# Residual loads issued one by one between the branch weights, up weights and embeddings held back, second branch's scratch copy written in the first tile

## The diff under test

The copy of the second branch's weights `wb` is made in tile 0 instead of tile 1, so that tile 1 reads the copy. The four loads of the residual (512 KB each) follow `wb0` to `wb3` one by one instead of standing together behind `wb1`. The first up weight `wug0` may be issued after `wo3` instead of `wo1`. The load of the embeddings `pbf`, and in tile 0 that of `wpp`, come after `wug5` in the middle of the B stage instead of after `wo2`. The scheduler's byte count of the load of x goes from 1 to 1.5 MB; the transfer is the same.

```diff
-            st = 0 if key[:4] in ("win2", "win3", "win4", "win5") or key[:2] == "wo" else (
-                1 if key[:4] in ("win6", "wug0", "wug1") or key[:2] in ("wa", "wb", "wu", "wp") and key[:3] != "wuv" else 2)
+            st = 0 if key[:4] in ("win2", "win3", "win4", "win5") or key[:2] in ("wo", "wb") else (
+                1 if key[:4] in ("win6", "wug0", "wug1") or key[:2] in ("wa", "wu", "wp") and key[:3] != "wuv" else 2)
@@ load_x
-                    in_=xT[t, :, h * 2048:(h + 1) * 2048].rearrange("p (k t) -> p k t", t=TT)), 1 << 20, after)
+                    in_=xT[t, :, h * 2048:(h + 1) * 2048].rearrange("p (k t) -> p k t", t=TT)), 3 << 19, after)
@@ r_stage
             for i in range(4):
                 fw.dma("sp", s_r[i], [], R[2 * i:2 * i + 2], lambda e, i=i, t=t: e.dma_start(
-                    out=resid[...], in_=xT[...]), 1 << 19, (gates["wb1", t],))
+                    out=resid[...], in_=xT[...]), 1 << 19, (gates[f"wb{i}", t],))
@@ b_stage
-            fw.dma("pool", s_p, [], [PB], lambda e, t=t: e.dma_start(out=pbf[...], in_=pT[t]), 1 << 19, (gates["wo2", t],))
-            if t == 0:
-                fw.dma("pool", s_wpp, [], [WPP], lambda e: e.dma_start(out=wpp[...], in_=w_pp), 1 << 20, (gates["wo2", t],))
...
-                        sg = wload(WB, f"wug{fc // 2}", w_up[fc // 2], SLOT, t, (gates["wo1", t],) if fc == 0 else ())
+                        sg = wload(WB, f"wug{fc // 2}", w_up[fc // 2], SLOT, t, (gates["wo3", t],) if fc == 0 else ())
...
+            fw.dma("pool", s_p, [], [PB], lambda e, t=t: e.dma_start(out=pbf[...], in_=pT[t]), 1 << 19, (gates["wug5", t],))
+            if t == 0:
+                fw.dma("pool", s_wpp, [], [WPP], lambda e: e.dma_start(out=wpp[...], in_=w_pp), 1 << 20, (gates["wug5", t],))
             for dp in range(4):
                 sp_ = wload(WB, f"wpg{dp}", w_pg[dp], SLOT, t)
```

More of the change, by code:

```diff
@@ L839, in r_stage @@
                 fw.dma("sp", s_r[i], [], R[2 * i:2 * i + 2], lambda e, i=i, t=t: e.dma_start(
-                    out=resid[:, 2 * i:2 * i + 2, :].rearrange("p k t -> p (k t)"), in_=xT[t, :, i * 1024:(i + 1) * 1024]), 1 << 19, (gates["wb1", t],))
+                    out=resid[:, 2 * i:2 * i + 2, :].rearrange("p k t -> p (k t)"), in_=xT[t, :, i * 1024:(i + 1) * 1024]), 1 << 19, (gates[f"wb{i}", t],))
             for dp in range(4):
@@ L864, in b_stage @@
             xbf, XB = xbfs[t % 2], XBs[t % 2]
-            fw.dma("pool", s_p, [], [PB], lambda e, t=t: e.dma_start(
-                out=pbf[:].rearrange("p k t -> p (k t)"), in_=pT[t]), 1 << 19, (gates["wo2", t],))
-            if t == 0:
-                fw.dma("pool", s_wpp, [], [WPP], lambda e: e.dma_start(out=wpp[:].rearrange("p k c -> p (k c)"), in_=w_pp), 1 << 20,
-                       (gates["wo2", t],))
             fcs = list(range(FC))
@@ L898, in b_stage @@
                         out=arena[:, fc, :], in0=v.ap[:], in1=ac, op=ALU.mult))
+            fw.dma("pool", s_p, [], [PB], lambda e, t=t: e.dma_start(
+                out=pbf[:].rearrange("p k t -> p (k t)"), in_=pT[t]), 1 << 19, (gates["wug5", t],))
+            if t == 0:
+                fw.dma("pool", s_wpp, [], [WPP], lambda e: e.dma_start(out=wpp[:].rearrange("p k c -> p (k c)"), in_=w_pp), 1 << 20,
+                       (gates["wug5", t],))
             for dp in range(4):
```

## The program it belongs to

```python
h = x @ w_in                              # 1024 x 8192: u, v, q, f, i, og, gA, gB
y_a = sgu_mixer(gelu(u), gelu(v), ...)    # spatial gate in blocks of 128 positions
y_b = hgrn2_mixer(q, f_pre, i_in, og, lb, g_norm)   # gated recurrence, chunks of 64
merged = (sigmoid(g_a) * (y_a @ w_branch[0])
          + sigmoid(g_b) * (y_b @ w_branch[1]))
x = layer_norm(ALPHA * x + merged @ w_out, ln1_g, ln1_b)
ffn = conv_ffn(x, w_up, conv_w, conv_b, w_down)     # w_up 1024 x 5632, w_down 2816 x 1024
ple = sigmoid(x @ ple_w_gate) * (p @ ple_w_proj)
x = layer_norm(ALPHA * x + ffn + ple, ln2_g, ln2_b)
```

## Where the time went without the edit

| | |
|---|---|
| runs | 2697.57, 3079.98, 3086.82 us |
| profiled execution | 2691.09 us, span 2689.5 us (slowest core; 2654.0 to 2689.5 over the cores) |
| PE / DVE / ACT / POOL busy | 2485.1 / 1735.1 / 1592.3 / 209.5 us (92 / 65 / 59 / 8%) |
| chain that ended last | PE 77%, DMA 12%, ACT 6%, DVE 3% |
| PE busy, 0 to 100 / 100 to 200 / 200 to 300 us | 71.75 / 85.79 / 93.28 us |
| PE busy, 500 to 600 / 600 to 700 us | 76.93 / 88.79 us |
| PE busy, 1300 to 1600 / 1600 to 1900 / 1900 to 2200 us | 290.59 / 291.35 / 291.19 us |
| granted PE clock, 200 to 300 / 500 to 600 / 1600 to 1900 us | 0.80 / 0.91 / 0.99 of full |
| DMA share, 100 to 200 / 500 to 600 / 1600 to 1900 us | 0.74 / 0.87 / 0.47 |

### One profiled run, no edit

The page is one execution under the profiler, slowest core; times in us unless marked ns, Lnnn a source line. Parts: engine busy times, 40 slices in busy tenths (PEclk is TensorE's granted clock), DMA queues, the critical chain, the costliest instruction groups (busy, mean ns, idle before and its releaser), DMA issues.

```text
span 2689.5 us, 39129 instructions; the slowest of 8 cores (2654.0 to 2689.5 us)
## 1 busy us (share of the span) xinstructions
PE 2485.1 (92%) x13666; PEld 1256.0 (47%) x13666; DVE 1735.1 (65%) x3043; ACT 1592.3 (59%) x2362; POOL 209.5 (8%) x567
## 2 busy tenths in 40 slices
PE   6889899878989999989999999999999999998797
PEld 4444354534445444454454544454444544553343
DVE  3855675647756487564875758756776658754664
ACT  4855784527755368462785649755686648842452
POOL 2101121010210001000010001000010000100010
PEclk9988799989999999999999999999999999998898
DMA  9967678697987648865345453455445453434243
GB/s 180 197 137 147 131 143 145 152 208 191 198 180 176 192 153 208 183 196 177 130 140 153 150 203 126 142 154 179 157 141 161 150 189 125 141 116 172 101 156 118
DMA packets 119709, 430.19 MB, mean 160 GB/s; under 512 B 13280, under 2 KB 13408, under 8 KB 119520
## 3 DMA queue, kind: packets, MB, share of 16 engines
q1 hardware_dynamic: 90000, 324.13, 35.0%
q0 software_dynamic: 29520, 103.56, 24.4%
HBM read 471.94 MB, written 59.24 MB: 198 GB/s over the span
## 4 chain that ended last, share of the span: by engine, by line
PE 77%; DMA 12%; ACT 6%; DVE 3%; issue 1%; POOL 0%; SPq 0%; ACTq 0%; POOLq 0%; DVEq 0%
PE pg L574 67%; PE pg L784 3%; DMA sb_wsl<-w_in 3%; PE pg L612 3%; DMA sb_wsl<-scr_win 2%; ACT sb_xbf L852 1%; DMA sb_wsl<-w_up 1%; DMA scr_wb<-sb_wsl 1%; DMA sb_wsl<-scr_wb 1%; DMA sb_xbf<-xT 1%; DMA sb_wsl<-w_o 1%; PE pg L907 1%; PE pg L665 1%; DMA sb_wsl<-w_b 1%; DMA scr_wug<-sb_wsl 1%
## 5 line engine op out<-in xcount | busy, mean ns | idle before, releaser
L574 PE MATMUL pg<-sb_xbf,sb_wsl 128*128 128x512 bf16 x6400 | 1491.5, 389 | 115.5 <-DMA sb_wsl<-w_in 39.5
L574 PEld LDWEIGHTS pg<-sb_xbf,sb_wsl 128*128 128x128 bf16 x6400 | 628.1, 100 | 873.9 <-issue 232.0
L574 PE MATMUL pg<-sb_arena,sb_wsl 128*128 128x512 bf16 x1408 | 311.2, 379 | 0.0
L829 DVE SCALAR_TENSOR_TENSOR sb_t32a<-sb_t32a,pg 128x512 f32<-128x512 f32 x96 | 65.8, 686 | 235.8 <-PE pg L574 229.0
L574 PEld LDWEIGHTS pg<-sb_arena,sb_wsl 128*128 128x128 bf16 x1408 | 137.2, 98 | 162.1 <-issue 0.3
L823 ACT ACTIVATE sb_t32a<-pg 128x512 f32<-128x512 f32 x96 | 56.8, 597 | 241.5 <-PE pg L574 218.2
L897 DVE TENSOR_TENSOR sb_arena<-pg,sb_t32b 128x512 bf16<-128x512 f32 x176 | 121.2, 689 | 105.8 <-PE pg L574 103.5
L886 DVE SCALAR_TENSOR_TENSOR sb_t32b<-sb_gs,sb_cst,sb_t32b 128x512 f32<-128x512 f32 x176 | 131.6, 748 | 82.8 <-ACT sb_t32b L884 81.9
L880 ACT ACTIVATE sb_gs<-pg 128x512 f32<-128x512 f32 x176 | 104.2, 592 | 115.7 <-PE pg L574 112.6
L677 DVE SCALAR_TENSOR_TENSOR sb_sh<-sb_sh,sb_el,pg 128x128 f32<-128x128 f32 x384 | 131.3, 342 | 40.9 <-PE pg L665 36.8
L881 POOL COPY sb_cy<-sb_gs 128x2 f32<-128x2 f32 x176 | 51.8, 294 | 1307.2 <-ACT sb_gs L880 1307.0
(11 more groups left out here) (150 smaller groups left out, 3388.2 us busy)
## 6 DMA issues: line engine op xcount, KB each, us to landing
sb_wsl<-scr_win SPq DMA_DIRECT2D x196, 512.0 KB, 4.2
sb_wsl<-scr_wug SPq DMA_DIRECT2D x66, 512.0 KB, 3.6
sb_wsl<-w_in POOLq DMA_DIRECT2D x60, 512.0 KB, 10.9
sb_wsl<-w_up POOLq DMA_DIRECT2D x55, 512.0 KB, 7.2
sb_wsl<-scr_wuv SPq DMA_DIRECT2D x55, 512.0 KB, 3.9
sb_wsl<-scr_wdn SPq DMA_DIRECT2D x40, 512.0 KB, 3.6
scr_win<-sb_wsl SPq DMA_DIRECT2D x32, 512.0 KB, 9.8
sb_resid<-xT SPq DMA_DIRECT2D x32, 512.0 KB, 7.8
```

The costliest lines, as they stand in the source:

```text
L574: last = e.matmul(out, lhsT=slot[:, k * 256 + j * 128:k * 256 + (j + 1) * 128], rhs=rhs3[:, k0 + k, :], start=(k0 + k == 0), stop=(k0 + k ...
L829: fw.dve([TH, v], [TH], lambda e, v=v, th=th: e.scalar_tensor_tensor(out=th, in0=th, scalar=1.0, in1=v.ap[:], op0=ALU.add, op1=ALU.mult), ...
```

## Timing with the edit

Faster: a run takes 0.97% less time than it did.

The changed kernel takes 2665.04 us (median of 15; lowest 2650.48) against 2687.41 us (median of 15; lowest 2679.03) for the kernel before. These medians take in runs in which one die, or both, had a lower granted clock; without them the means are 2660.4 and 2686.4 us, 26 us less, the ratio is 0.9903 and its 95% interval 0.988 to 0.9926. The profiled execution took 2654.79 us; spans over the cores are 2632.7 to 2653.2 us.

A forecast was written before the change was run, and what follows sets the result against it. TensorE, busy 92% of the span, was taken to set the end, with most idle time in the first two tiles. 15 - 10 + 8 + 4 + 3 = 20 us off 2691 gave 2671 us, likely 2645 to 2700.

The forecast's parts named there:

- The bound: Whole run: TensorE, busy 92% of the span, sets the end; from the third tile on it idles under 9 us of 300.
- The copy of wb in tile 1, 15 us gained: Tile 1, 500 to 600 us: without the copy and with wb read as bf16, about 15 of 23 idle us return.
- The copy in tile 0, 10 us lost: Tile 0: four copies may each hold a slot some 8 us longer, partly hidden behind H work; about 10 us lost.
- The residual loads, 8 us over the tiles and 4 in tile 0: Behind wb1: ending the 2 MB burst gains about 8 us in late wb waits, 4 us in tile 0's w_in waits.
- Up weights and embeddings, 3 us: Window around wo: these loads leave it for the B stage, where they have tens of us of slack; 3 us gained.
- The scheduler's new order, taken as nothing: Scheduler's instruction order: counted as nothing in the sum, though it can go either way by 10 us.
- The other side: Tile 0: copies hold three slots in a row, TensorE's clock falls, new order costs 10 us; about 2715 us, within 2%.

## Afterwards

### Why the prediction was right in the sum, and which terms were off

It forecast 20 us less, 2671 us with a range of 2645 to 2700 us, and "within 2%"; the kernel took 2665.04 us, and its ratio to before is 0.9903 [0.988, 0.9926], which is 26 us less.

The main cause: the residual loads no longer stand in one burst of 2 MB ahead of a weight that TensorE needs next. With only these loads put back into the burst, and the order of all else kept, the changed kernel is at 0.9971 [0.9947, 0.9994] of before instead of 0.9903, and 9.3 us longer in tiles 2 to 7; with only these loads spread in the finished order of the kernel before, that kernel is at 0.9974 [0.9953, 0.9996] and 9.2 us shorter in the same tiles. These 9 us come out in both orders. The two ratios of the changed kernel, 0.9903 and 0.9971, lie 18 us apart; where the other 9 us arise the stages do not show.

A second cause is shown for the kernel before, and not within the whole change: the up weights and embeddings no longer stand between the `wo` loads on the GpSimd queue. Held back alone they make the kernel 15 us faster (0.9943 [0.991, 0.9977]). Taken out of the change they leave 0.9936 [0.9909, 0.9962], 9 us less gain by the middle values; the intervals overlap, and the stages of that run are, added up, not longer than those of the whole change. How the rest of the 26 us divides between these loads, the byte count and the copy stays open. The four parts alone come to 0, 15, 9 and 11 us by their middle values, 35 in all against 26, each known to some 9 us either way; that the gains do not add is likely but not shown.

That the sum came out is in part luck: a term of 15 us that brought nothing that can be shown, and one of 10 us lost that is not seen either, stand beside one of 3 us that was 15 us alone.

Point by point:

- *The bound.* The forecast said that little was to be had from the third tile on, where TensorE stands still under 9 us of 300. On the slowest core it was 8.7 to 9.4 us between 1300 and 2200 us, but 18.7 and 16.9 us in the third and fourth tile (means over the cores). The gain was small per tile, but it came in six tiles: 11.4 of 24.7 us by the stages.
- *The copy of wb in tile 1, 15 us gained.* Wrong in size. With the copy alone the kernel is as before (1.0007 [0.998, 1.0033]). Taken out of the change, it makes the R stage of tile 1 5.5 us longer, but the tile only 1.1 us, because the B stage behind it is 7.4 us shorter. The step that failed was to take the idle time of a stretch (23 us from 500 to 600) as the price of one link in its chain. The copies of `wa` and `win` stayed in the same rotation of slots, and TensorE's wait for the float32 `wb` (5.9 us in tile 1) became a wait for its scratch copy (7.8 us after).
- *The copy in tile 0, 10 us lost.* Too much: with the copy taken out of the change, tile 0 is 2.1 us shorter. The net of both terms, 5 us gained, lies within the intervals of both runs, and so does nothing at all.
- *The residual loads, 8 us over the tiles and 4 in tile 0.* The size of the 8 us was right: 9.2 us when they alone are moved in the old order, 9.3 when they alone are moved back in the new one, over tiles 2 to 7. That was luck, for the wait was the wrong one. The forecast expected the waits for `scr_wb`, the copy of `wb`, to fall; they went from 7.9 to 7.0 us in tiles 3 to 6. It had itself noted that `wb0` stands ahead of the burst. What stood behind it was the next gate weight: its wait is 14.2 us with the burst and 5.2 without, tiles 2 to 6 in the new order. In the kernel before it was only 6.1 us; spreading the loads in the old order takes 4 us of waits for these two weights away, and about 5 us of TensorE's busy time for the same matmuls in tiles 2 to 7, for which no run shows the cause. The 4 us in tile 0 can't be read from single executions; the `w_in` load there goes out on the GpSimd queue and the burst on the SyncE queue, so they did not share a queue.
- *Up weights and embeddings, 3 us.* A term much too small: 15 us alone. The forecast saw that the loads leave the stretch, and gave them slack in the B stage, but did not price the load that stood behind them: the fourth `wo` of tile 0 took 25.39 us on the slowest core. With them held back, the median landing of `w_o` on that core falls from 12.4 to 7.1 us, the stretch from 35.2 to 16.3 us, and the granted clock in it rises from 0.86 to 1.00 (medians). The Trainium skill, "DMA: Bandwidth & Descriptors", section "Queues, rings and completion order", says that an SDMA engine takes turns between the queues that have work, a packet at a time; if so, a load gets its queue's share only after what stands ahead of it in the same queue. The landings agree as far as order goes: the second up weight took 15.6 us, `pbf` 17.6, `wpp` 22.7, the third up weight 26.0 and the `wo` behind them 25.39, and they landed in order of issue.
- *What the shorter stretch gave back.* In the whole change the "wo" stretch of tile 0 is 15.8 us shorter and the B stage behind it 13.4 us longer: H work that had filled the wait (138 matmuls in the stretch before, 109 after) moved into B, and B's idle time went from 9.8 to 15.3 us.
- *The scheduler's new order, taken as nothing.* Not shown to be nothing: the byte count alone gave 0.9957 [0.9917, 0.9998], 11 us where the forecast allowed the order 10 us either way. It changes no transfer's size, but through the scheduler it also changes the order of the weight loads on the GpSimd queue in tile 0, so it is not shown whether the engines' order or the loads' order brings this. Within the whole change it is worth 6 us or nothing; this stays open.
- *The other side.* The forecast feared that copies in tile 0 hold slots and the clock falls during stalls, and put 2715 us to it without adding that up. In the R stage of tile 0, where the copies now stand, the idle time went from 15.7 to 17.9 us, and the granted clock did not fall (0.93 before, 0.95 after, medians).

### What to carry to other kernels

When loads share a queue and land in order of issue, price the load that stands behind the ones you move, by its time from issue to landing, and not the wait that bears the neighbour's name; here a late `wo` took 25.39 us, and a gate weight behind a burst cost 14.2 us of waits instead of 5.2. The idle time of a stretch isn't the price of one link of its chain: as long as other links of the same length stay, the wait changes its name. Where a program orders itself by a cost model, even a modelled byte count moves loads; move the transfer once more in the finished order with everything else held fixed, for only that parts the effect of the transfer from that of the new order.

### What was not expected of the hardware

With the last `wo` load of tile 0 behind the up weights and embeddings, TensorE's granted clock in the "wo" stretch was 0.86 (median of the cores, 0.78 on the slowest), with only 6.9 us of 35.2 idle. It was 1.00 on all eight cores in each of the five kernels that hold these loads back, and had medians of 0.86 to 0.95 in the six that do not. On one core the 16 matmuls of the last `wo` took 4.36 us at 0.78 and 3.61 us with the loads held back. So beside its idle time such a stall came with slower matmuls; that time counts as busy, and no list of waits shows it.
